# HGRN gated keys as the difference of neighbouring exponentials, in a bidirectional hybrid backbone on eight cores

**Profiler page.** The page is one execution under the profiler, slowest core; times in us unless marked ns, Lnnn a source line. Parts: engine busy times, 40 slices in busy tenths (PEclk is TensorE's granted clock), DMA queues, the critical chain, the costliest instruction groups (busy, mean ns, idle before and its releaser), DMA issues.

```text
span 2605.8 us, 48553 instructions; the slowest of 8 cores (2579.0 to 2605.8 us)
## 1 busy us (share of the span) xinstructions
PE 2257.4 (87%) x15852; PEld 1174.5 (45%) x15852; DVE 1396.5 (54%) x2728; ACT 1285.2 (49%) x2112; POOL 833.8 (32%) x938
## 2 busy tenths in 40 slices
PE   2469788978599999999996979788869999999997
PEld 1235455545244444444444545545534444444443
DVE  3567888788414343434227888787852434243422
ACT  4657767687424333333327686767763323232321
POOL 0257868686210000000006687867631000000000
PEclk9689999999799999999999999999989999999999
DMA  8666564854565566665636747476136565655463
GB/s 246 128 98 113 102 117 84 142 94 83 150 194 177 178 204 189 196 190 155 184 100 122 121 83 125 83 134 105 45 126 212 176 188 192 198 190 179 153 186 121
DMA packets 139222, 381.81 MB, mean 147 GB/s; under 512 B 12576, under 2 KB 34592, under 8 KB 136544
## 3 DMA queue, kind: packets, MB, share of 16 engines
q1 hardware_dynamic: 111040, 299.25, 37.3%
q0 software_dynamic: 27936, 79.44, 20.4%
HBM read 421.64 MB, written 74.45 MB: 190 GB/s over the span
## 4 chain that ended last, share of the span: by engine, by line
PE 65%; DVE 9%; ACT 8%; issue 8%; DMA 7%; POOL 2%; SPq 0%; DVEq 0%; ACTq 0%; POOLq 0%
PE pj L1005 58%; DVE u_s L2116 3%; PE pj L1047 2%; DMA rr_s<-xT 2%; DMA o_cat<-och_s 2%; DMA rh_s<-ada_w 2%; ACT hT_s L1502 1%; DVE och_s L2197 1%; PE pO L1161 1%; ACT rh_s L1661 1%; POOL sgg_s L2823 1%; DMA tn_s<-ada_w 1%; PE pO L1150 1%; DVE rh_s L2183 1%; DVE am_s L2524 1%
## 5 line engine op out<-in xcount | busy, mean ns | idle before, releaser
L1005 PE MATMUL pj<-hT_s,rh_s 128*128 128x512 bf16 x3520 | 769.7, 381 | 16.3 <-ACT hT_s L1502 9.8
L1005 PEld LDWEIGHTS pj<-hT_s,rh_s 128*128 128x128 bf16 x3520 | 345.2, 98 | 435.9 <-issue 25.9
L2621 DVE TENSOR_TENSOR rh_s<-pj,u_s 128x512 bf16<-128x512 f32 x220 | 152.2, 692 | 566.9 <-PE pj L1005 502.1
L1005 PE MATMUL pj<-rh_s 128*128 128x512 bf16 x1760 | 382.8, 379 | 1.9 <-DVE rh_s L2621 1.9
L1960 ACT ACTIVATE u_s<-pj 128x512 f32<-128x512 f32 x220 | 130.8, 594 | 464.1 <-PE pj L1005 463.9
L1005 PEld LDWEIGHTS pj<-rh_s 128*128 128x128 bf16 x1760 | 172.1, 98 | 210.0 <-issue 2.8
L2116 DVE SCALAR_TENSOR_TENSOR u_s<-u_s,g_s,pP 128x128 f32<-128x128 f32 x624 | 214.0, 343 | 57.7 <-PE pP L1088 13.5
L1005 PE MATMUL pj<-hT_s,hw_s 128*128 128x512 bf16 x960 | 227.0, 386 | 12.8 <-ACT hT_s L1502 7.5
L1005 PE MATMUL pj<-hT_s,rr_s 128*128 128x512 bf16 x640 | 159.2, 396 | 5.4 <-ACT rh_s L1543 2.9
L1005 PE MATMUL pj<-hT_s,gw_s 128*128 128x512 bf16 x640 | 157.8, 391 | 5.4 <-DVE rh_s L2214 2.5
L2538 DVE SCALAR_TENSOR_TENSOR rr_s<-pj,small_s,rr_s 128x512 f32<-128x512 f32 x96 | 72.1, 751 | 157.8 <-PE pj L1005 157.8
(11 more groups left out here) (191 smaller groups left out, 3581.5 us busy)
## 6 DMA issues: line engine op xcount, KB each, us to landing
rh_s<-w_up_b SPq DMA_DIRECT2D x220, 512.0 KB, 3.9
rh_s<-w_down_b SPq DMA_DIRECT2D x80, 704.0 KB, 4.3
w_up_b<-w_up POOLq DMA_DIRECT2D x44, 512.0 KB, 6.9
tn_s<-ada_w POOLq DMA_DIRECT2D x80, 256.0 KB, 5.7
rh_s<-w_out_b SPq DMA_DIRECT2D x40, 512.0 KB, 4.3
rr_s<-xT SPq DMA_DIRECT2D x8, 2048.0 KB, 15.0
ro_s<-rope SPq DMA_DIRECT2D x32, 512.0 KB, 6.2
w_down_b<-w_down POOLq DMA_DIRECT2D x16, 704.0 KB, 8.9
```

Source lines behind the costliest of these rows:

```text
L1005: i = pe.matmul(po[:, :], lhsT=w[:, kc, :], rhs=src[:, kc, :], start=(kc == 0), stop=(kc == nk - 1))
L2621: ve.tensor_tensor(out=act[:, j, :], in0=pu[:, :], in1=gate[j % 2], op=ALU.mult).then_inc(s["pj_dve"], 1)
```

**Timings so far.**

- median of 3 runs: 2598.68 us (2598.63 to 2606.5)
- profiled execution: 2606.87 us, span of the slowest core 2605.8 us
- PE / DVE / ACT / POOL busy: 2257.4 / 1396.5 / 1285.2 / 833.8 us
- 290 to 485 us (195 us): PE / DVE / ACT / POOL: 162.74 / 160.31 / 142.87 / 150.33 us
- 485 to 710 us (225 us): 176.88 / 158.55 / 150.56 / 138.66 us
- 1330 to 1830 us (500 us): 413.03 / 379.27 / 347.69 / 339.34 us
- 830 to 1330 us, feed-forward (500 us): 499.06 / 175.38 / 161.28 / 1.06 us

**Reference program.**

```python
def hgrn_gate(z, lb):
    f = lb + (1.0 - lb) * jax.nn.sigmoid(z)
    logf = jnp.log(jnp.maximum(f, GATE_FLOOR))
    k = (1.0 - lb) * jax.nn.sigmoid(-z)          # = 1 - f
    return heads(logf, H_A), heads(k, H_A)

# in a chunk, with bcum = cumsum(logf):
o = jnp.einsum("bhts,bhsv->bhtv", A, vc) + jnp.einsum("bhtd,bhdv->bhtv", qc * jnp.exp(bcum), S)
S = jnp.exp(b_last)[..., 0, :, None] * S + jnp.einsum("bhsd,bhsv->bhdv", kc * jnp.exp(b_last - bcum), vc)
```

**Change tried.** With b the running sum of the log gates, key times exp(-b) of a token is exp(-b) of that token less exp(-b) of the token before it (for the backward direction, after it), since the key is one minus the gate. So exp(-b) is taken over the whole buffer of sums, with the zero columns between the chunks, and the gated key is the difference of two views of it that lie one column apart. The late scan is a column wider, so that the column at its outer edge is written too. The key instruction, its semaphore, its buffer and a small table for it go; what waited for it waits for the logarithm.

```diff
@@ log sums, VectorE
-                ones = cs(C_M33, 264)
-                first, second = LNF[d][:, 0, :], LNF[d][:, 1, :]
-                sum1, sum2 = BX[d][:, 0:264], BX[d][:, 265:529]
+                ones, ones1 = cs(C_M33, 264), cs(C_M33, 265)
                 if d == 0:
-                    late_ln, late, early_ln, early = second, sum2, rev(first), rev(sum1)
+                    late_ln, late = LNF[d][:, 263:528], BX[d][:, 264:529]
+                    early_ln, early = rev(LNF[d][:, 0:264]), rev(BX[d][:, 0:264])
                 else:
-                    late_ln, late, early_ln, early = rev(first), rev(sum1), second, sum2
+                    late_ln, late = rev(LNF[d][:, 0:265]), rev(BX[d][:, 0:265])
+                    early_ln, early = LNF[d][:, 264:528], BX[d][:, 265:529]
                 if part == 0:
-                    mine(ve.tensor_tensor_scan(out=late, data0=ones, ...
+                    mine(ve.tensor_tensor_scan(out=late, data0=ones1, ...
@@ buffers
+        BP = [BX[d][:, 2 * d:2 * d + 528].rearrange("p (h c t) -> p c h t", h=2, t=33)[:, :, :, 0:32] for d in range(2)]
-        KK = [rsn[d][:, :] for d in range(2)]
@@ gate_logits, ScalarE
-                    aw.wait_ge(s["k"], C("k", p + (d,)))
+                    aw.wait_ge(s["ln"], C("ln", p + (d,)))
@@ ret_copy, ScalarE
-                    aw.wait_ge(s["k"], C("k", (l, j - 1, 1)))
+                    aw.wait_ge(s["ln"], C("ln", (l, j - 1, 1)))
@@ decays, ScalarE
-                ac.activation(out=BB[d], in_=BB[d], func=AF.Exp, scale=-1.0).then_inc(s["en"], 1)
+                ac.activation(out=BX[d][:, 0:529], in_=BX[d][:, 0:529], func=AF.Exp, scale=-1.0).then_inc(s["en"], 1)
@@ gated_keys, GpSimd
-                    gw_.wait_ge(s["k"], C("k", (l, j, d)))
                     gw_.wait_ge(s["en"], C("en", (l, j, d)))
-                    po.tensor_tensor(out=c3(blk(Km[d], b)), in0=c3(KK[d]), in1=BB[d], op=ALU.mult).then_inc(s["Km"], 1)
+                    po.tensor_tensor(out=c3(blk(Km[d], b)), in0=BB[d], in1=BP[d], op=ALU.subtract).then_inc(s["Km"], 1)
@@ keys, GpSimd (gone, with its two calls in each slot)
-                    gw_.wait_ge(s["ln"], C("ln", (l, j, d)))
-                    if l == 1 and j == 0:
-                        gw_.wait_ge(s["nt"], C("nt", (("nn", 0, NBLK - 2), KC - 1)))
-                    if (l, j) in prev_hgrn:
-                        gw_.wait_ge(s["Km"], C("Km", prev_hgrn[(l, j)] + (d,)))
-                    po.tensor_scalar(out=KK[d], in0=SG[d], scalar1=sm(O_NOML + o_), scalar2=sm(O_OML + o_),
-                                     op0=ALU.mult, op1=ALU.add).then_inc(s["k"], 1)
```

**Predicted.** No single engine was taken as the limit, but four engines handing tiles on in fixed order. 4.7 us of chain plus 7 us of ScalarE's wait, less 1 us for the wider exponential, gave about 11 us: 2588 us, between 2572 and 2600.

**After the run.** The edit saved 1.4% of the run time.

The changed kernel takes 0.9855 of the time of the kernel before, 95% interval 0.9833 to 0.9876, so 2561 us where the kernel before had 2598.68 us. The profiled execution took 2569.17 us; its slowest core is core 3, where that of before was core 4.

The account below looks back on a forecast made before the run.

Parts of the forecast that it names:

- best case: Upper part of the forecast range: half of ScalarE's 35.3 us wait for the keys reaches the end; bound 2572 us.
- No engine alone sets the pace in the mixers: HGRN project-and-gate slots: no single engine is the limit; TensorE's idle time, 32 and 87 us, can be won.
- Removing the keys is 70.6 us of GpSimd: HGRN slots: the change removes GpSimd's 80 key instructions, 886 ns each, 70.6 us, adding nothing in their place.
- The gated-key instruction stays at about 1250 ns: GpSimd's gated keys: one tensor-tensor of the same shape, subtraction for multiplication, still about 1250 ns.
- losing case: GpSimd runs against VectorE's scans, or the subtraction takes 150 ns more, 12 us in all: about 2608 us; slower, chance 0.08.
- The wider exponential costs 20 ns and the scan 3 ns each: ScalarE's second exponential, 512 to 529 columns: 20 ns, 80 times, 1.6 us; late scan one column wider, about 3 ns.
- 4.7 us in the chain: The key instructions' own pieces in the chain, 1.17 + 2.02 + 0.77 + 0.78 us, counted as gained in full.
- a fifth of ScalarE's 35.3 us of waits: ScalarE's next sigmoid waited for the keys in 22 pieces; 7 us of this was counted as gained.
- ScalarE's wait for the keys mostly passes to the sigmoid's logits from TensorE: Before ScalarE's next sigmoid: most of the 35.3 us wait moves to the logits from TensorE; little sets the end.
- GpSimd set free could collide with VectorE's scans: GpSimd, no longer held, runs its remaining instructions against VectorE's scans, mean 841 ns; one way to about 2608 us.

**Why the prediction was wrong.**

The forecast was 2588 us, 11 us less, with a range of 2572 to 2600 us; the kernel came 1.45% faster, about 38 us, outside the range on the fast side. The direction was right. Even its best case, in which half of ScalarE's wait for the keys reached the end, comes to about 2577 us by its own terms (4.7 + 17.7 - 1 = 21.4 us less), so that nothing in it stood behind the bound of 2572 us.

The main cause of the measured time is that GpSimd is 84.2 us less busy in the HGRN slots (833.8 to 749.6 us): the 80 key instructions, 70.6 us, are gone, and the 80 gated-key instructions take 12.1 us less. By the middle values each brought about half of the gain. With the keys and ScalarE's wait for them put back, the kernel took 0.9928 of the time before; with the old gated-key instruction put back as well, 1.0005; with neither, 0.9855. Some figures below are of the two mixer stretches, which run from the first head norm to the last HGRN sigmoid and leave out the start and the second feed-forward part; they became 35.2 us shorter by the median over the cores.

- **No engine alone sets the pace in the mixers, and TensorE's idle time there is what can be won.** That held: TensorE is busy as long as before (2257.4 and 2254.4 us), the two mixer stretches lost 35.2 us, and the rest of the kernel stayed at 784 us.
- **Removing the keys is 70.6 us of GpSimd.** That held.
- **The gated-key instruction stays at about 1250 ns, a subtraction for a multiplication.** This step failed, and it is the main one. The mean went from 1250 to 1100 ns and the median from 1188 to 1045 ns. A run with four forms side by side showed that it is not the subtraction: 1040 (product) and 1068 ns (difference) on two views of one tile with the same gaps, 1187 and 1189 ns where one operand lay in another tile without gaps. The forecast had no term for it, and its losing case even had the instruction 150 ns slower. With all else as before, the new form is worth the step from 1.0005 to 0.9928, about 20 us by the middle values, for 11.4 us of its own time by the medians; by the intervals it is anything from 7 to 33 us, and by the mixer stretches 14.3 us. VectorE was busy about 12 us less with it (1394.9 to 1383.1 us, median over the cores), which the forecast did not have either.
- **The wider exponential costs 20 ns and the scan 3 ns each.** Without weight. The exponential's 20 ns were too high, its mean went from 644 to 645 ns; the late scan's median stayed at 704 ns. A kernel with only the two widenings took 1.0005 (0.9988 to 1.0023).
- **What the keys set of the end is their 4.7 us in the chain and a fifth of ScalarE's 35.3 us of waits.** This step failed too, by its first term: 4.7 us for GpSimd's own time. Together the two terms were 12 us; taking the keys from the kernel that already had the new gated keys brought 0.9928 to 0.9855, about 19 us (5 to 33 us by the intervals). Keys for which ScalarE did not wait at all left the two mixer stretches 14.5 us longer than the changed kernel's, and in runs timed together on one chip such keys took 11.0 us, and in a variant that doesn't wait for the logarithm 17.4 us, more than keys of one column. A likely reason, not shown by itself, is that the chain names one instruction at each step, while GpSimd's fixed order carries a later start on through its own next instructions.
- **ScalarE's wait for the keys mostly passes to the sigmoid's logits from TensorE, and a fifth, 7 us, reaches the end.** The size was about right: between full-length keys with the wait and without, the stretches differ by 5.5 us, and the runs on one chip by 8.4 us (2.0 us against the variant free of the logarithm). Where it goes was wrong: the sigmoid's table load waited 35.3 us for GpSimd and 5.4 us for TensorE before, and 6.0 us for TensorE after; with the sigmoids themselves its waits for TensorE rose from 16.0 to 19.4 us only. With keys of one column and the wait kept, ScalarE was held for 14.5 us and the kernel still took 0.9858.
- **GpSimd set free could collide with VectorE's scans.** The scans did get longer, and it did no net harm: the early scan's mean rose from 867 to 998 ns and the late one's from 841 to 862 ns, while the gated queries' fell from 959 to 863 ns; VectorE was busy 12.3 us less by the median over the cores. The Trainium skill, page "SBUF — State Buffer", section "SBUF: two separate sides", describes a port pair that VectorE and GpSimd hold in turn for a whole instruction. The trace has the spread that this would make, late scans between 644 and 1856 ns in the kernel before, but no run here took the port apart from the rest.

What stays open: why the new form of the gated keys brings more by the middle values than its own 11.4 us, and how much of that is VectorE's 12 us; no run changed one without the other. Nor is it settled why instructions of one column, 31.9 us of GpSimd's busy time, left the end where it was.

**What to carry to other kernels.**

Where four engines hand tiles to each other in a fixed order and each is about 60 to 84% busy, start the price of a cut on a helper engine from all of its instructions' time, not only from the pieces of it that stand in the chain: here 84 us less on GpSimd, which had 2% of the chain, gave 38 us. It is no fixed share, as 31.9 us of one-column instructions cost nothing that could be seen. Look up an instruction's cost by how its operands lie as well as by its shape; a row of the same shape with other operands can be off by 12%. A wait that shows in the profile is not yet a cost: shorten the thing waited for and keep the wait, and see whether the end moves.

**What the runs showed of the hardware.**

- A GpSimd tensor-tensor of 128x512, f32 in and bf16 out, took 1040 to 1068 ns with both operands as views of one tile one column apart (runs of 32 in 33), and 1187 to 1189 ns with one operand in another tile without gaps. A subtraction with its operands in two tiles, one of them a column spread over 128, took 1042 ns, and an addition of two operands without gaps in one tile 1092 ns (medians, kernel before). So two tiles alone do not make the longer time; whether unlike patterns do was not tried. The Trainium skill, page "GPSIMD Engine Reference", section 3.1, puts a two-input elementwise instruction at about 2.6 cycles per element at 1.2 GHz; by that an estimate for 512 elements is 1109 ns, and the measured values lie 4 to 6% below it and 7% above it.
- A GpSimd tensor-scalar of one column took 404 ns in the mean where the one of 512 columns took 890 ns: cutting an instruction 512-fold saved a little over half of its time.
- GpSimd's choice of operands showed in VectorE's time: with the kernel else alike, VectorE was busy 1394.9 us beside gated keys of 1185 ns and 1383.1 us beside gated keys of 1040 ns (medians). 80 more tensor-tensors on GpSimd, 99.0 us, made VectorE busy 32 us longer; 80 tensor-scalars of 69.8 to 71.0 us changed it by less than 4 us.
- ScalarE's exponential on 529 columns in one run took 645 ns, on 512 columns in runs of 32 it took 644 ns: the 17 more columns cost 1 ns.
